# A fifth w_in panel multiplied with the scaled x before the final h is written, with w_ada panels homed in rows of x that are no longer read

## The diff under test

`EARLY` gains two entries, the two b_gate blocks of w_in panel 5; their raw products are parked in x's rows 4 and 5, and a fifth bias pass goes with them. w_in panel 3 no longer frees the blocks of the scaled x, panel 5 does. w_ada panels 12, 14 and 15, and both panels of the pairs that come with w_in panels 7, 9 and 10, go into two new slots in x's rows 0 to 3. `zbuf` and `convb` move up by 34,400 bytes in R2. The order of the loads, of the passes on w_ada, and of ScalarE's and VectorE's work changes with it. Of the five bias passes the first two stand around the last blocks of w_in panel 4 and the other three after the three units of the first half of panel 6. The lines left out of the diff are the names of two semaphores, `X_SLOTS = (8, 9)`, and the size of `biasT`.

```diff
@@ -38,9 +38,11 @@
 
-EARLY = [(0, 0, 2), (1, 0, 3), (0, 1, 4), (1, 1, 5), (2, 0, 6), (2, 1, 7), (0, 2, 0), (1, 2, 1)]
-
-BIAS = [("bias", no) for no in range(4)]
+EARLY = [(0, 0, 2), (1, 0, 3), (0, 1, 4), (1, 1, 5), (2, 0, 6), (2, 1, 7), (0, 2, 0), (1, 2, 1),
+         (2, 2, 8), (2, 3, 9)]
+EARLY_PANELS = (0, 1, 2, 3, 5)
+
+BIAS = [("bias", no) for no in range(5)]
 ROWS = list(range(16)) + BIAS + [(p, p + 1) for p in range(16, 48, 2)]
...
@@ -150,14 +152,16 @@
         self.slot_home = [self.ring[:, n, :] for n in range(NSLOT)] + [V(SCR, 0, BF16, [4096])] + [
-            self.ring[:, SHARED_SLOT, 2048 * i:2048 * i + 2048] for i in range(2)] + [V(R1, 34880, BF16, [4096])]
+            self.ring[:, SHARED_SLOT, 2048 * i:2048 * i + 2048] for i in range(2)] + [V(R1, 34880, BF16, [4096])] + [
+            V(R2, 8720 * i, BF16, [4096]) for i in range(2)]
         self.shT = V(SCR, 8192, BF16, [KC, 32])
-        self.part = V(R1, 34880, F32, [8, TH])
+        part, parked = V(R1, 34880, F32, [8, TH]), V(R2, 4 * 4360, F32, [2, TH])
+        self.part = [part[:, row, :] for row in range(8)] + [parked[:, row, :] for row in range(2)]
 
         self.ya = V(R1, 34880, BF16, [8, T])
         self.yb = V(R1, 34880 + 17408, BF16, [8, T])
-        self.zbuf = V(R2, 0, F32, [4, 1122])
-        self.convb = V(R2, 17952, F32, [4, T])
+        self.zbuf = V(R2, 34400, F32, [4, 1122])
+        self.convb = V(R2, 52352, F32, [4, T])
 
...
@@ -298,9 +302,10 @@
 
-    panels = [("w_ada", p) for p in range(10)] + [("w_in", 3), ("w_ada", 10), ("w_ada", 11), ("w_ada", 12), ("w_in", 4)]
-    panels += [("w_ada", p) for p in range(13, 16)]
-    slots = [SQ_SLOT if no == 10 else no - 1 if what == "w_in" else no % 2 for what, no in panels]
+    first = [(("w_ada", p), p % 2) for p in range(9)] + [(("w_in", 3), 2), (("w_ada", 9), 1), (("w_ada", 10), SQ_SLOT)]
+    first += [(("w_in", 5), 3), (("w_in", 4), 1), (("w_ada", 11), 0), (("w_ada", 12), X_SLOTS[0]), (("w_ada", 13), 0)]
+    first += [(("w_ada", 14), X_SLOTS[1]), (("w_ada", 15), X_SLOTS[0])]
+    panels, slots = [panel for panel, _ in first], [slot for _, slot in first]
     ticks = {}
...
@@ -311,8 +316,8 @@
 
-    for i in range(5, 12):
-        add("w_in", i, 1 if i in (6, 8, 10) else 0)
+    for i in range(6, 12):
+        add("w_in", i, 1 if i in (7, 9, 10) else 0)
     for i in range(12, 16):
...
@@ -337,8 +342,8 @@
     for what, no in panels[len(slots):panels.index(("w_in", 16))]:
-        apart = what == "w_ada" and no % 2 == 1
-        slots.append(SCR_SLOT if apart else ring % NSLOT)
+        apart = what == "w_ada"
+        slots.append(X_SLOTS[no % 2] if apart else ring % NSLOT)
         ring += not apart
...
@@ -372,7 +377,7 @@
 
-    return K.full.after(("free", k) if k < KC - 1 else ("raw", 7, 2))
+    return K.full.after(("free", k) if k < KC - 1 else ("raw", 9, 2))
 
...
@@ -509,15 +514,15 @@
         reader[b] = [(K.actd, "ln0")]
-    def by_channel(names, pan, k, what, used=None):
+    def by_channel(names, pan, k, what, used=None, off=0, cols=TH0):
 
         pe.wait_ge(*K.actd.after((what, k)))
         pe.wait_ge(*K.dved.after((what, k)))
         if k == 0:
             open_units[:] = [(i, t, next_bank(name + (t,), sig)) for i, (name, sig) in enumerate(names) for t in range(3)]
         for i, t, b in open_units:
-            o0, n = TH0[t]
-            ins = pe.matmul(PS[:, b, 0:n], lhsT=pan[:, k, i * 128:(i + 1) * 128], rhs=K.hT[:, k, o0:o0 + n], start=k == 0,
+            o0, n = cols[t]
+            ins = pe.matmul(PS[:, b, 0:n], lhsT=pan[:, k, i * 128:(i + 1) * 128], rhs=K.hT[:, k, off + o0:off + o0 + n], start=k == 0,
                             stop=k == KC - 1)
...
@@ -540,69 +545,94 @@
 
-    early = [K.first[0], K.first[1], K.first[2], None]
+    early = [K.first[0], K.first[1], K.first[2], None, None]
     for no in (1, 2):
         pe.wait_ge(*K.firsts[no].after("w"))
         for i in range(2):
             g = 2 * no + i
             group(("raw", g), K.evA, early[no], i, K.hT if EARLY[g][0] < 2 else K.hT[:, :, 2:TH], KC, TH0 if EARLY[g][0] < 2 else TT)
             flush()
-            if g > 2:
-                ada_rows(g + 5)
-                pend.append(lambda p=g + 5: ada_columns(p))
+            if i == 1:
+                ada_rows(7 + no)
+                pend.append(lambda p=7 + no: ada_columns(p))
 
 
     n3, early[3] = next_panel("w_in", 3)
     names3 = [(("raw", 6), K.evA), (("raw", 7), K.evD)]
     for k in range(KC):
-        by_channel(names3, early[3], k, "gain", ("free", k))
+        by_channel(names3, early[3], k, "gain")
+        if k == 1:
+            flush()
         if k == 3:
+            ada_rows(10)
+            pend.append(lambda: ada_columns(10))
+        if k == 5:
             flush()
-        if k in (9, 15):
-            p = 11 if k == 9 else 12
-            ada_rows(p)
-            if k == 9:
-                pend.append(lambda: ada_columns(11))
-        if k == 11:
+
+
+    n5, early[4] = next_panel("w_in", 5)
+    names5 = [(("raw", 8), K.evA), (("raw", 9), K.evD)]
+    for k in range(KC):
+        by_channel(names5, early[4], k, "gain", ("free", k), 2, TT)
+        if k == 5:
+            ada_rows(11)
+            pend.append(lambda: ada_columns(11))
+        if k == 7:
             flush()
-    ada_columns(12)
+    ada_rows(12)
+    pend.append(lambda: ada_columns(12))
 
 
     n4, pan4 = next_panel("w_in", 4)
     names4 = [(("A", 0, 3), K.evA), (("A", 1, 3), K.evD)]
-    for k in range(8):
+    for k in range(10):
         by_channel(names4, pan4, k, "hT")
-    for p in range(13, 16):
+        if k == 0:
+            flush()
+        if k == 3:
+            ada_rows(13)
+            pend.append(lambda: ada_columns(13))
+        if k == 5:
+            flush()
+    for p in (14, 15):
         ada_rows(p)
         for k in (2 * p - 18, 2 * p - 17):
             by_channel(names4, pan4, k, "hT")
         ada_columns(p)
 
 
+    def bias(no):
+
+        rows(BIAS[no], K.shT, early[no])
+        flush()
+        pend.append(lambda: ada_columns(BIAS[no]))
+
     pe.wait_ge(*K.dved.after(("sh", 7)))
-    for no in range(4):
-        if no == 1:
-            for k in (14, 15):
-                by_channel(names4, pan4, k, "hT")
-            K.panel_end[n4] = ("A", 1, 3, 2)
-        rows(("bias", no), K.shT, early[no])
-        flush()
-        pend.append(lambda no=no: ada_columns(("bias", no)))
-    K.panel_end[n3] = ("ada", ("bias", 3))
-    flush()
-
-
-    for jp in range(1, 4):
+    bias(0)
+    for k in (14, 15):
+        by_channel(names4, pan4, k, "hT")
+    K.panel_end[n4] = ("A", 1, 3, 2)
+    bias(1)
+    K.panel_end[n3] = ("ada", BIAS[3])
+    K.panel_end[n5] = ("ada", BIAS[4])
+
+
+    for jp in (2, 3):
         for i in range(2):
             j = 2 * jp + i
             no = 3 * jp + i
-            if no > 4:
-                n, pan = next_panel("w_in", no)
+            n, pan = next_panel("w_in", no)
+            if j == 4:
+                for t in range(3):
+                    group(("A", 0, j), K.evA, pan, 0, K.hT, KC, TH0, (t,))
+                    bias(2 + t)
+                flush()
+            else:
                 group(("A", 0, j), K.evA, pan, 0, K.hT, KC, TH0)
                 flush()
-                group(("A", 1, j), K.evD, pan, 1, K.hT, KC, TH0)
-                K.panel_end[n] = ("A", 1, j, 2)
-                tick("w_in", no)
+            group(("A", 1, j), K.evD, pan, 1, K.hT, KC, TH0)
+            K.panel_end[n] = ("A", 1, j, 2)
+            tick("w_in", no)
         no = 3 * jp + 2
...
@@ -929,7 +959,7 @@
             act.wait_ge(*K.full.after(("raw", g, t)))
-            act.copy(out=K.part[:, EARLY[g][2], o0:o0 + n], in_=PS[:, K.bank_of[("raw", g, t)], 0:n]).then_inc(
+            act.copy(out=K.part[EARLY[g][2]][:, o0:o0 + n], in_=PS[:, K.bank_of[("raw", g, t)], 0:n]).then_inc(
                 *K.evA.done(("raw", g, t)))
...
@@ -940,19 +970,22 @@
         raw(g)
-        if g > 2:
-            rows(g + 5)
-    for k in range(6):
+        if g % 2 == 1:
+            rows(8 + g // 4)
+    rows(10)
+    raw(6)
+    for k in range(4):
         h_prompt(k)
     rows(11)
-    h_prompt(6)
-    h_prompt(7)
-    raw(6)
+    for k in range(4, 8):
+        h_prompt(k)
+    act.wait_ge(*K.dved.after(("hT", 4)))
+    act.wait_ge(*K.actd.after(("hT", 4)))
+    raw(8)
     rows(12)
-    h_prompt(8)
-    h_prompt(9)
-    for p in range(13, 16):
-        rows(p)
+    for p in range(12, 16):
+        if p > 12:
+            rows(p)
         h_prompt(2 * p - 16)
...
@@ -977,26 +1010,29 @@
 
+    rows(BIAS[0])
     act.wait_ge(*K.actd.after(("hT", 15)))
     act.wait_ge(*K.dved.after(("hT", 15)))
     act.wait_ge(*K.p["p_sc"].after("s"))
-    for j in range(4):
+    for j in (3, 0, 1, 2):
         state(j)
     def c_early(j):
 
         g = EARLY.index((0, j, [2, 4, 0][j]))
         act.wait_ge(*K.modv.after(("bias", g // 2)))
```

(112 more changed lines are left out.)

## What the kernel has to compute

```python
mod = (jax.nn.silu(c) @ w_ada + b_ada).reshape(n, N_MOD, 1, D_MODEL)
sh_m, sc_m, gt_m, sh_f, sc_f, gt_f = [mod[:, i] for i in range(N_MOD)]
h = _rms(x, g_mix) * (1 + sc_m) + sh_m
proj = h @ w_in
b_gate, c_gate, hc, u, v, ga, gb = jnp.split(proj, idx, axis=-1)
z = c_gate * hc
zfull = jnp.concatenate([conv_prefix.astype(z.dtype), z], axis=1)
conv = sum(w_conv[k] * zfull[:, k:k + s] for k in range(CONV_WIDTH))
ya = b_gate * conv
```

## Where the time went without the edit

| what | value |
|---|---|
| time, median of 2 runs | 1791.26 us |
| span of the profiled execution, slowest of 8 cores | 1787.8 us |
| spans of the 8 cores | 1776.0 to 1787.8 us |
| mean granted TensorE clock, by core | 0.980 to 0.983 |
| TensorE busy | 1708.9 us, 96% of the span |
| weight loads busy | 1258.7 us, 70% |
| VectorE busy | 983.5 us, 55% |
| ScalarE busy | 380.3 us, 21% |
| GpSimd busy | 127.6 us, 7% |
| chain that ended last | PE 89%, DMA 9%, issue 1%, DVE 1% |

### Profiler output for the unedited kernel

The page is one execution under the profiler, slowest core; times in us unless marked ns, Lnnn a source line. Parts: engine busy times, 40 slices in busy tenths (PEclk is TensorE's granted clock), DMA queues, the critical chain, the costliest instruction groups (busy, mean ns, idle before and its releaser), DMA issues.

```text
span 1787.8 us, 36420 instructions; the slowest of 8 cores (1776.0 to 1787.8 us)
## 1 busy us (share of the span) xinstructions
PE 1708.9 (96%) x13500; PEld 1258.7 (70%) x13500; DVE 983.5 (55%) x2050; ACT 380.3 (21%) x777; POOL 127.6 (7%) x189
## 2 busy tenths in 40 slices
PE   3597999999999999999999999999999999999997
PEld 1364665466777777756678887888888788888764
DVE  0502723055655555434675666876666787666557
ACT  4334201421121222111531111001111100111122
POOL 0100101000000001100000000000000000000100
PEclk8699999999999999999999999999999999999998
DMA  9999897096677766794827774346444434644525
GB/s 253 159 171 153 148 148 137 1 168 113 105 131 129 129 120 119 126 221 115 142 54 134 133 167 86 72 86 156 87 80 80 87 72 85 157 82 85 87 56 201
DMA packets 55883, 216.09 MB, mean 121 GB/s; under 512 B 3808, under 2 KB 6368, under 8 KB 54048
## 3 DMA queue, kind: packets, MB, share of 16 engines
q0 software_dynamic: 45824, 174.07, 57.1%
q1 hardware_dynamic: 9456, 39.30, 6.3%
q10 hardware_dynamic: 432, 0.38, 0.1%
HBM read 374.63 MB, written 13.18 MB: 217 GB/s over the span
## 4 chain that ended last, share of the span: by engine, by line
PE 89%; DMA 9%; issue 1%; DVE 1%; ACT 0%; POOL 0%; DVEq 0%; SPq 0%; ACTq 0%; POOLq 0%
PE PS L674 51%; PE PS L405 17%; PE PS L814 7%; PE PS L745 7%; DMA ring<-w_ada 3%; PE PS L627 3%; PE PS L520 2%; DMA ring<-w_out 2%; DMA ring<-w_in 2%; DMA R<-xT 1%; PE PS L453 1%; DMA R<-h_kept 1%; PE PS L424 1%; DVE R L1874 0%; PE PS L440 0%
## 5 line engine op out<-in xcount | busy, mean ns | idle before, releaser
L674 PE MATMUL PS<-R,ring 128*128 128x272 bf16 x4124 | 495.6, 279 | 0.6 <-DMA R<-h_kept 0.4
L674 PEld LDWEIGHTS PS<-R,ring 128*128 128x128 bf16 x4124 | 402.3, 98 | 77.0 <-issue 2.9
L674 PE MATMUL PS<-R,X 128*128 128x272 bf16 x2988 | 362.8, 279 | 0.0
L674 PEld LDWEIGHTS PS<-R,X 128*128 128x128 bf16 x2988 | 291.5, 98 | 56.1 <-issue 0.6
L405 PE MATMUL PS<-R,ring 128*128 128x363 bf16 (+2 forms) x1504 | 240.4, 321 | 3.8 <-DMA ring<-w_out 2.3
L405 PEld LDWEIGHTS PS<-R,ring 128*128 128x128 bf16 x1504 | 147.9, 99 | 92.2 <-issue 10.1
L1525 DVE TENSOR_TENSOR X<-ring 128x1024 bf16<-128x1024 bf16 x213 | 136.6, 685 | 44.9 <-DMA ring<-w_in 38.0
L1062 ACT COPY R<-PS 128x272 f32<-128x272 f32 x142 | 54.7, 385 | 485.3 <-PE PS L674 477.7
L745 PE MATMUL PS<-R,ring 128*128 128x363 bf16 (+1 forms) x768 | 121.0, 318 | 0.7 <-ACT MISC L1076 0.7
L1547 DVE TENSOR_TENSOR R<-PS,R 128x272 f32<-128x272 f32 x142 | 62.5, 441 | 96.6 <-ACT R L1062 95.9
L1567 DVE TENSOR_TENSOR PS<-R,PS 128x272 f32<-128x272 f32 x142 | 63.3, 446 | 90.9 <-ACT R L1191 59.9
(11 more groups left out here) (259 smaller groups left out, 1812.8 us busy)
## 6 DMA issues: line engine op xcount, KB each, us to landing
ring<-w_ada POOLq DMA_DIRECT2D x44, 1024.0 KB, 12.4
ring<-w_fi POOLq DMA_DIRECT2D x44, 1024.0 KB, 8.6
ring<-w_in POOLq DMA_DIRECT2D x31, 1024.0 KB, 14.6
ring<-w_fo POOLq DMA_DIRECT2D x16, 1024.0 KB, 8.0
R<-xT SPq DMA_DIRECT2D x4, 2180.0 KB, 21.6
R<-xT SPq DMA_DIRECT2D x8, 1088.0 KB, 21.3
ring<-w_pab POOLq DMA_DIRECT2D x16, 512.0 KB, 12.1
R<-h_kept SPq DMA_DIRECT2D x6, 1088.0 KB, 9.1
```

Source lines behind the costliest of these rows:

```text
L674: ins = pe.matmul(PS[:, b, 0:QT], lhsT=left[:, k, :], rhs=right[k][:, QT * s:QT * s + QT], start=first and k == 0, stop=k == 7, skip_group ...
```

## Measured

Slower: a run takes 0.74% more time than it did.

The changed kernel takes 1804.17 us (median of 9 runs, 1801.42 to 1805.36) against 1790.56 us for the kernel before, run beside it. The ratio is 1.0074, 95% interval 1.0063 to 1.0086: about 13 us slower, where 7 us faster was forecast. Some executions of the kernels here are several per cent longer, with a granted clock of 0.81 to 0.93 on the cores of one die or both, and the ratios leave them out. The span of the profiled execution is 1802.2 us against 1787.8, 14.4 us more, and TensorE is busy for 1712.5 us of it against 1708.9. So 10.8 us of what came in is waiting, and 3.6 us is busy time: the extra pass, and matmuls at a lowered clock.

A forecast was written before the change was run, and what follows sets the result against it. TensorE was taken to bound the stage, with DMA just ahead of it. Idle -6, clock -2.5 and the extra pass +1.3 gave -7 us on 1791.3: 1784 us, range 1777 to 1791.

The forecast's parts named there:

- Nothing later takes it back, since TensorE is bound by its own work there: Behind the stage from 134 to 223 us: the whole 7 us gain was to remain, with no later loss.
- The shift passes spread among units hide their copies: At the shift passes placed among TensorE's units: their copies were to cost no waiting; no separate size given.
- The last would land near 178 us and be asked for near 182, so the 5.1 us hole closes: Before the pass on the last early w_ada panel: its load was to arrive in time, removing TensorE's 5.1 us wait.
- Idle falls from 10.8 to about 5 us: TensorE's idle time from 134 to 223 us was to shrink, counted as -6 us.
- The clock gives back about half of its 5.3 us: From 134 to 223 us, the lowered granted clock's cost of 1.8 + 3.5 us was to shrink by 2.5 us.
- The one alternative named: Last early w_ada panel lands 25 us after issue at 166 us; TensorE stands about 9 us; 1794 us; no own chance.

## Afterwards

### Why the prediction was wrong

The kernel came out 0.74% slower (1.0063 to 1.0086) where 7 us faster was forecast. The main cause is two sets of waits that the change brings along, beside the early multiplication of the fifth panel: the load of the third pair of w_ada panels (the two that TensorE needs right after w_in panel 10) goes out too late, and the small copies that belong to the shift passes stand behind long work on VectorE and ScalarE. Taking away either one gained about 10 us, and with both taken away the kernel stands at 0.9974 of the one before (0.9963 to 0.9985).

- **"Nothing later takes it back, since TensorE is bound by its own work there": wrong, and worth about 10 us.** This is the step that failed first of all: the prediction put everything behind the sixth w_in panel at nothing. But the change also passes the w_ada pairs after w_in panels 7, 9 and 10 and homes all of them in the same two places. GpSimd issues its loads in a fixed order, and the third pair's load had to wait for the second pair's pass; it went out at 270 us, with TensorE due to use it at 285 and w_in panel 11 behind it in the queue, and the three were not all there before 294. TensorE stood for 3.54 + 4.38 us, and what came next ran at a lowered clock (1.50 against 1.06 us for the pair's pass, 9.91 against 7.57 for 48 matmuls, 2.8 us), 10.7 us in all. With two homes of its own for the third pair the kernel gained 9.9 us; with the homes left alone and the passes after panels 6, 8 and 10, two panels apart, it gained 10.4. Before the change one of the two homes of the third pair was emptied by the second too, but 31 us ahead of its next use and not 15.
- **"The shift passes spread among units hide their copies": wrong, and worth 8 to 10 us.** The prediction named room beside TensorE's work and no other work of the engines that copy. On VectorE the second and the third copy of a shift result each come behind the product and convolution of an early block, 7.05 us from copy to copy (202.15 to 209.20), while TensorE comes around every 3.6 us (its shift passes at 197.3 and 200.9), and one PSUM bank takes the turned results of all of them. For these TensorE waited 0.95 + 3.44 us. It waited 2.05 us more for ScalarE's copy of the fifth pass, which stood behind a c_gate that itself needed VectorE's copy of the fourth result. The 144 matmuls behind that took 24.4 us instead of 22.4. With VectorE's copies moved ahead of the convolutions and ScalarE's ahead of the c_gate, no work removed, 0.45 us of waits were left and the kernel gained 9.7 us (8.3 us by its trace). The Trainium skill, "PSUM — Partial Sum Buffer", section "Engine vs sequencer instructions", states that VectorE's queue is strictly first in, first out; by that rule a 0.2 us copy is as late as all that stands ahead of it, and the trace agrees: VectorE runs its copy at 202.15, straight after the convolution's last piece, and TensorE's next turn of a result follows at 202.48.
- **"The last would land near 178 us and be asked for near 182, so the 5.1 us hole closes": half.** The late homes were foreseen, about 153 us for the first load into x's rows and about 166 us for the last, and the trace has 153.48 and 166.53. But the landing of the last was taken as its old time plus one panel. It landed at 183.9, 17.4 us after its issue: GpSimd issues nothing from 133.1 to 153.5 (20.4 us of waiting on ScalarE's shifts of h), the DMA queue runs dry in it (0.15 busy from 146 to 154 us), and then four w_ada panels go out within 13 us, the last of which is there 30 us after the first was issued. The hole shrank from 5.08 to 2.94 us, and the clock after it was lowered still (12 matmuls in 3.82 us, against 2.05 for the twelve before it).
- **"Idle falls from 10.8 to about 5 us": it rose to 13.5 over the same 89 us.** From 131 to 213 us the waits of the changed kernel add up to 13.8 us, against 11.0 before: 6.4 of them are the shift copies, 2.9 the last w_ada panel, 2.2 the bank changes between panels 3, 5 and 4 (1.36 + 0.81, forecast as about 1). Without the 6.4 they would be 7.4, which is still above the 5.
- **"The clock gives back about half of its 5.3 us": not in this kernel.** From 134 to 179 us the granted clock rose from 0.96 to 1.00 as forecast, but from 179 to 223, where the waits now stand, it fell from 0.92 to 0.84: about 7.0 us lost in all against 5.3 before. Two profiled executions of the kernel with both faults mended read 0.98 and 0.98 in the one (about 1.8 us lost) and 1.00 and 0.88 in the other (about 5.3), so what that kernel gets back stays open.
- **What was right:** the extra panel does fill the holes it was put beside (42.2 us of TensorE in 45 where it was 35.9), and with both faults mended the change is worth 0.26%, 4.7 us, against the 7 forecast. The one alternative named, a DMA queue held up by late homes, was right in kind, but it was placed at the last early panel alone, with 25 us from issue to landing and 9 us of standing (measured: 17.4 and 2.94), while the larger loss came 100 us later.

The Trainium skill, "DMA: Bandwidth & Descriptors", section "Anatomy of one DMA — SWDGE (gpsimd) path", says that DMA engines do not wait on semaphores and that any such wait happens on the issuing sequencer before dispatch. The trace agrees: in the 24 us before 270 GpSimd issues nothing while the DMA engines are only 0.65 busy, and w_in panel 11 goes out 1.4 us after the issue of the pair ahead of it.

What stays open: whether the 20.4 us in which GpSimd waits for x's first rows could be filled. In the kernel's plan no home was free in that stretch (GpSimd's next ring slot came free with TensorE's pass at 155.0 us), and nothing was tried there. The gain of the mended kernel is short of the forecast by 2.3 us. The waits on the last two early w_ada panels, 1.97 + 0.78 us in one profiled execution of it and 1.43 + 3.06 in another, are of that size, but no run takes them away. Nor did a run move VectorE's copies without ScalarE's.

### What to carry to other kernels

When a change moves loads into new homes, write down for every load the moment its home is let go, not only for those beside the change, and compare the distance to its next use with the time that it and the loads behind it in the same in-order queue need: 15 us was too little for three panels that took 23.9 us from the first issue to the last landing, 31 us was enough. When small copies that release a bank are spread among long work, look at the consumer's whole order: two 0.2 us copies, each behind about 7 us of product and convolution, and a third of ScalarE's that hung on them, cost this kernel about as much as the late pair. Two edits that each gain the same amount may mend two faults or the same one; run them together before naming one. Here the gains added up, 1.00% against 0.55 + 0.54.

### What the runs showed of the hardware

The clock fell after short stops, and not in proportion to them. In the changed kernel, behind the wait of 2.94 us, a pass of 16 narrow matmuls took 1.05 us in place of 0.62 and the next twelve matmuls 3.82 us in place of 2.05, 2.2 us more together; the granted clock from 184 to 189 us was 0.50, which is the lower of the two levels, 1.2 GHz. Behind 5.08 us in the kernel before, the same two took 1.04 and 3.11 us, 1.5 us more. Behind 3.03 us in the kernel with only the copies moved they took 1.04 and 2.91, 1.3 us more. Behind 1.97 us in the kernel with both edits the pass still took 0.62 us, but the twelve matmuls 3.54. After a wait of 0.95 us alone the next matmuls were not slower (2.61 us for 16, 2.64 before it). After 3.54 and 4.38 us close together the pair's pass and 48 matmuls took 2.8 us more than elsewhere, and the granted clock from 260 to 300 us was 0.87. So a single stop of 2 to 5 us cost 1.3 to 2.2 us beyond itself over the matmuls counted here, and its length alone did not say how much.

Loads of 1 MB on GpSimd's queue took about 8 us each where several went out close together: four panels were there 30.4 us after the issue of the first (153.48 to 183.93), 7.6 us each, and three in 23.9 us (270.07 to 293.99), 8.0 us each.
